# Expert weights of a block picked by VectorE instead of GpSimd, with a block table built without a scan

**Trace summary.** How to read it: one execution, slowest core, us unless ns; L and a number is a source line. 1 busy time by engine, 2 the same in 40 slices (tenths; PEclk the granted TensorE clock), 3 DMA queues, 4 the chain that set the end, 5 groups by cost and what they waited for, 6 DMA issues and landing times. The chain is left out here.

```text
span 2194.1 us, 33298 instructions
## 1 busy us (share of the span) xinstructions
PE 2054.7 (94%) x10408; PEld 965.8 (44%) x10409; DVE 1275.1 (58%) x1309; ACT 818.8 (37%) x1002; POOL 372.9 (17%) x376
## 2 busy tenths in 40 slices
PE   5999999989979999999999799957999999999997
PEld 1554454434433333333333355533444544444453
DVE  4974434410029898989888546665443544366562
ACT  3552322311125555555555322223333333354351
POOL 1000200000005444412452000002121211111111
PEclk9999999999989999999999899968999999999999
DMA  7322312151152444144511253317464846488863
GB/s 276 101 87 77 90 40 96 38 150 48 53 145 65 117 113 96 53 101 103 117 58 58 79 192 116 116 40 277 125 201 109 272 132 199 111 275 280 284 211 68
DMA packets 135314, 283.48 MB, mean 129 GB/s; under 512 B 12524, under 2 KB 45300, under 8 KB 135095
## 3 DMA queue, kind: packets, MB, share of 16 engines
q1 hardware_dynamic: 116784, 230.13, 33.0%
q0 software_dynamic: 12048, 43.60, 8.6%
q10 hardware_dynamic: 6390, 8.54, 1.1%
HBM read 218.93 MB, written 63.31 MB: 129 GB/s over the span
## 5 line engine op out<-in xcount | busy, mean ns | idle before, releaser
L1036 ACT ACTIVATE prob<-ring 128x1024 f32<-128x1024 f32 (+1 forms) x320 | 272.4, 894 | 199.6 <-PE ring L966 182.8
L1083 DVE TENSOR_TENSOR den<-den,prob 128x1024 f32<-128x1024 f32 (+3 forms) x256 | 325.8, 1273 | 33.4 <-ACT prob L1036 13.8
L980 PE MATMUL ops<-prob,v 128*64 128x512 f32 (+3 forms) x1280 | 272.3, 544 | 12.6 <-ACT prob L1036 8.2
L1725 ACT ACTIVATE act_g<-gps 128x512 f32<-128x512 f32 x40 | 23.9, 597 | 417.3 <-PE gps L1670 417.3
L1670 PE MATMUL gps<-o_hi,x_hi 128*128 x640 | 154.9, 386 | 10.7 <-DVE o_hi L1748 8.0
L1670 PE MATMUL ups<-o_lo,x_hi 128*128 x640 | 151.2, 379 | 0.0
L1638 POOL DMA_INDIRECT out_dram<-ys,idx_to x39 | 62.6, 1605 | 515.3 <-DVE ys L1781 431.1
L980 PEld LDWEIGHTS ops<-prob,v 128*64 128x64 f32 x1280 | 77.3, 136 | 144.9 <-issue 89.5
L465 PE MATMUL acc<-w_hi,u_hi 128*128 128x512 f16 x512 | 124.2, 387 | 0.0
L962 PE MATMUL ring<-t_lo,t_hi 128*128 128x512 f16 (+3 forms) x320 | 112.7, 355 | 10.9 <-PEq L87 10.9
L921 POOL TENSOR_TENSOR ada_sum<-ada_rows,cond 128x512 f32<-128x512 f32 x8 | 8.8, 1100 | 664.9 <-DMA ada_rows<-in_ada_w_dram 392.8
(11 more groups left out here) (321 smaller groups left out, 3509.9 us busy)
## 6 DMA issues: line engine op xcount, KB each, us to landing
t_hi<-in_moe_w_gate_dram SPq DMA_DIRECT2D x16, 2048.0 KB, 9.3
t_lo<-in_moe_w_up_dram SPq DMA_DIRECT2D x16, 2048.0 KB, 14.4
down_stage<-in_moe_w_down_dram SPq DMA_DIRECT2D x16, 2048.0 KB, 7.6
ada_rows<-in_ada_w_dram SPq DMA_DIRECT2D x64, 256.0 KB, 2.8
w_stage<-in_fox_w_in_dram SPq DMA_DIRECT2D x12, 1024.0 KB, 8.3
vt<-in_x_dram SPq DMA_DIRECT2D x16, 512.0 KB, 4.7
s_v<-vt ACTq DMA_DIRECT2D x32, 256.0 KB, 2.0
v<-s_v SPq DMA_DIRECT2D x8, 1024.0 KB, 12.1
```

What stands on the lines that cost most here:

```text
L980: mm = nc.tensor.matmul(ops[c % 2][rows, w0:CH], v[sl][:, j, rows], prob[i % NPROB][:, a, w0:CH], start=(j == 0), stop=(i == last_of[c]), ...
L1036: nc.scalar.activation(prob[n % NPROB][:, :, w0:CH], ring[r % NRING][:, :, w0:CH], ACT.Exp).then_inc(exp_done, 1)
L1083: nc.vector.tensor_tensor(d, d, pr, ALU.add).then_inc(den_step, 1)
```

**Starting point.**

- time, median of 3 runs: 2197.73 us (2195.95 to 2197.84)
- profiled execution: time, span: 2195.95 us, 2194.1 us
- TensorE matmul busy: 2054.7 us (94%)
- VectorE busy: 1275.1 us (58%)
- ScalarE busy: 818.8 us (37%)
- GpSimd busy: 372.9 us (17%)
- mean granted clock of TensorE: 0.969 of full
- share of the ended-last chain, by engine: PE 29%; DVE 1%; issue 1%; DMA 1%; ACT 1%

**Task.**

```python
u = rms_norm(h, norm_gain[i, 1]) * (1.0 + sc2) + sh2
h = h + g2 * moe_ffn(u, router_w, router_b, moe_w_gate[i], moe_w_up[i], moe_w_down[i])
...
    counts = jnp.bincount(e_flat, length=E)
    padded = (counts + MOE_BLOCK - 1) // MOE_BLOCK * MOE_BLOCK
    pad_end = jnp.cumsum(padded)
...
    blk_expert = jnp.minimum(jnp.searchsorted(pad_end, jnp.arange(NBK) * MOE_BLOCK, side='right'), E - 1)

    def run(args):
        xb, e = args
        hid = jax.nn.silu(xb @ w_gate[e]) * (xb @ w_up[e])
        return hid @ w_down[e]
...
    w = w / jnp.sum(w, axis=-1, keepdims=True)
    y = expert_dispatch(xt, eidx, w_gate, w_up, w_down)
    return jnp.einsum('tk,tkd->td', w.astype(u.dtype), y).reshape(B, S, D)
```

**Modification.** In `merge` the table is built in another way. Before, a block was compared with its neighbour (`same`), and a scan counted blocks within an expert. Now each block's expert start is the sum of the block counts of the experts that lie behind it (`own_first`), and the flag of row 1 is the number of experts whose first block (`first`) is this one. In `experts` the copy of a block's routing weight out of `xg` moves from GpSimd, just ahead of the next gather, to VectorE, as the last operation of the block before (`take_weight`), and once ahead of the loop. The gather of block b now waits at its head for the turn of block b - 2 and for its weight, also for the first blocks.

```diff
--- before.py
+++ after.py
@@ -1150,10 +1150,10 @@
         cnt_i = m.sb("cnt_i", [P, E], I32)
         nblk = m.sb("nblk", [P, E])
         ends = m.sb("ends", [P, E])
+        first = m.sb("first", [P, E])
         past = m.sb("past", [P, NBT, E], F16)
         own = m.sb("own", [P, NBT])
-        same = m.sb("same", [P, NBT])
-        within = m.sb("within", [P, NBT])
+        own_first = m.sb("own_first", [P, NBT])
         yps = [m.ps(f"yps{i}", [P, D]) for i in range(2)]
         tps = m.ps("tps2", [P, KT, P])
         rps = m.ps("rps", [P, 2, E])
@@ -1481,7 +1481,6 @@
                     nc.vector.scalar_tensor_tensor(out=w_lo[:, k], in0=stage[k], scalar=WS, in1=w_hi[:, k],
                                                    op0=ALU.mult, op1=ALU.subtract).then_inc(s["wo_lo_ready"], 1)
                 then(nc.vector.memset(tally[:, :], 0.0))
-                then(nc.vector.memset(same[:, 0:1], 0.0))
                 dve.wait_ge(rb_in, FROM + 16)
                 dve.wait_ge(s["iotas"], FROM + 8)
                 for t in range(TT):
@@ -1508,6 +1507,7 @@
                 then(ts(cnt_i[:, :], cnt_i[:, :], 7, None, ALU.arith_shift_right))
                 then(nc.vector.tensor_copy(nblk[:, :], cnt_i[:, :]))
                 then(nc.vector.tensor_tensor_scan(ends[:, :], K["ones"][:, 0:E], nblk[:, :], 0.0, ALU.mult, ALU.add))
+                then(tt(first[:, :], ends[:, :], nblk[:, :], ALU.subtract))
                 dve.wait_ge(s["other_ps"], FROM + 2)
                 then(ts(other_row[:, :], last_other[:, :], 0.0, None, ALU.is_equal))
                 then(tt(other_row[:, :], other_row[:, :], tps[:, KT // 2, 0:E], ALU.mult))
@@ -1521,14 +1521,18 @@
                 nc.vector.tensor_copy(table[:, 3, 0:1], ends[:, E - 1:E]).then_inc(s["token_ready"], 1)
                 then(tt(past[:, :, :], over(ends[:, :], NBT), spread(blk[:, :], E), ALU.is_le))
                 then(red(own[:, :], past[:, :, :], AX.X, ALU.add))
+                then(tt(past[:, :, :], past[:, :, :], over(nblk[:, :], NBT), ALU.mult))
+                then(red(own_first[:, :], past[:, :, :], AX.X, ALU.add))
                 then(ts(own[:, :], own[:, :], float(E - 1), None, ALU.min))
-                then(tt(same[:, 1:NBT], own[:, 1:NBT], own[:, 0:NBT - 1], ALU.is_equal))
                 then(nc.vector.tensor_copy(table[:, 0], own[:, :]))
-                then(ts(table[:, 1], same[:, :], -1.0, 1.0, ALU.mult, ALU.add))
                 then(ts(table[:, 2], table[:, 0], 1, None, ALU.bitwise_and))
-                then(nc.vector.tensor_tensor_scan(within[:, :], same[:, :], same[:, :], 0.0, ALU.mult, ALU.add))
-                then(stt(out=own[:, :], in0=own[:, :], scalar=float(E), in1=within[:, :], op0=ALU.mult, op1=ALU.add))
+                then(stt(out=own[:, :], in0=own[:, :], scalar=float(E), in1=blk[:, :], op0=ALU.mult, op1=ALU.add))
+                then(tt(own[:, :], own[:, :], own_first[:, :], ALU.subtract))
                 then(ts(table[:, 4], own[:, :], float(E * E - 1), None, ALU.min))
+                then(tt(past[:, :, :], over(first[:, :], NBT), spread(blk[:, :], E), ALU.is_equal))
+                then(red(own[:, :], past[:, :, :], AX.X, ALU.add))
+                then(nc.vector.tensor_copy(table[:, 1], own[:, :]))
+
 
 
 def experts(nc, source, K, dram, out):
@@ -1611,13 +1615,10 @@
             def _(pool):
                 def gather(b, p):
 
+                    since(pool, s["x_turned"], b - 1)
+                    since(pool, s["weight_ready"], b - 1)
                     column = entry(pool, 4, b, E * E - 1)
-                    if not isinstance(b, int) or b > 1:
-                        e = entry(pool, 0, b - 2, E - 1)
-                        pool.wait_ge(s["x_turned"], FROM + b - 1)
-                        nc.gpsimd.tensor_copy(weight[:, p:p + 1], xg[:, p, bass.ds(pool.snap(e + D), 1)]).then_inc(s["weight_ready"], 1)
                     nc.gpsimd.tensor_copy(idx[:, p:p + 1], token[:, bass.ds(column, 1)]).then_inc(s["idx_ready"], 1)
-                    since(pool, s["weight_ready"], b - 1)
                     pool.wait_ge(s["idx_ready"], FROM + b)
 
                     pool.sem_inc(s["idx_seen"], 1)
@@ -1777,11 +1778,17 @@
                         if not isinstance(b, int) or b > 2:
 
                             dve.wait_ge(y_out, b * 16 - 32)
-                        dve.wait_ge(s["weight_ready"], FROM + b)
                         nc.vector.scalar_tensor_tensor(out=ys[:, 1 - p], in0=yps[:, :], scalar=weight[:, 1 - p:2 - p], in1=mod2[:, 3],
                                                        op0=ALU.mult, op1=ALU.mult).then_inc(s["ys_ready"], 1)
+                        dve.wait_ge(s["ys_ready"], FROM + b)
+                    take_weight(b + 1, 1 - p)
+
+                def take_weight(b, p):
+                    e = entry(dve, 0, b, E - 1)
+                    nc.vector.tensor_copy(weight[:, p:p + 1], xg[:, p, bass.ds(dve.snap(e + D), 1)]).then_inc(s["weight_ready"], 1)
 
                 take_x(0, 0)
+                take_weight(0, 0)
                 for n, kind in enumerate(KINDS[:2]):
                     dve.wait_ge(K["first_hi"], FROM + n + 1)
                     nc.vector.scalar_tensor_tensor(out=w_lo[kind][:, 0:KT, :], in0=stage[kind], scalar=WS, in1=w_hi[kind][:, 0:KT, :],
```

**Effect.** Slower: a run takes 1.7% more time than it did.

| | before | changed |
|---|---|---|
| time, median | 2197.32 us | 2233.43 us (2233.15 to 2233.79) |
| ratio | | 1.0166, 95% interval 1.0148 to 1.0183 |
| profiled execution: time, span | 2195.95 us, 2194.1 us | 2233.38 us, 2231.6 us |
| TensorE matmul busy | 2054.7 us | 2068.5 us |
| VectorE busy | 1275.1 us | 1284.3 us |

The account below looks back on a forecast made before the run. TensorE was taken as packed in the expert stage, VectorE as alone on the path at the stage border; 3.7 + 0.6 + 0.6 - 1.4 + 0.6 = +4.1 us gave 2201.8 us, range 2199.0 to 2205.0.

Parts of the forecast that it names:

- The added table operations, +3.7 us: Merge stage's end, VectorE alone on path: four added operations some 4.0 us, two short 0.2, less about 0.7 dropped.
- The shorter first up transfer, -1.4 us: Border of the stages: third gather, 0.5 MB, waits for block 0's end, giving the 12.78 us up transfer back about 1.4.
- +0.6 us twice, for the weight reads around the first block: VectorE's table read and weight copy before the first low half, and again at block 0's end ahead of h_lo.
- +0.6 us for two stalls at the change of experts: Expert stage, where VectorE is on the path at a change of experts: two stalls may grow 0.3 us each.
- Later blocks lose nothing: Blocks after the first: VectorE's copy fits in front of h_lo, where it waits up to 5.1 us; no cost.
- The price of a read and a copy, 0.6 us: VectorE around block 0: a table entry's load of 0.31 us plus a copy, put at +0.6 us each time.

**Why the prediction was wrong.**

The main cause of the 36.1 us is one wait. Before it copies the next block's weight, VectorE now waits for its own `ys`, and its sequencer stops there. The four table reads behind the wait, 0.7 us each, then stand between `ys` and `h_lo` instead of being done while longer operations run. With that wait taken away, by giving each block's weight a column of its own, and the rest of the change kept, the kernel took 2198.91 us instead of 2233.43; with the wait and one idle table read put into the kernel before, and nothing else, it took 2228.91 us against 2196.55 for the kernel before beside it.

- **The added table operations, +3.7 us: right.** Four operations of 1.0 us were added, and three short ones, not two; from its first 816-element operation to its end the table took 7.80 us instead of 4.14. The new table alone, in the kernel before, measured +4.5 us of kernel time, with an interval from about 2.4 to 6.6 us. In the changed kernel's profile the expert stage nevertheless begins 0.6 us earlier than before: the table was begun 2.9 us earlier there (1475.84 and 1478.71 us), and from its end to the stage's first transposes it took 2.24 us instead of 3.65.
- **The shorter first up transfer, -1.4 us: right in kind, a little high.** With the third gather moved out from beside it (1520.34 instead of 1500.37 us) it went from 12.78 to 11.36 us. Over all profiles it took 12.38 to 12.78 us in the four kernels with the gather in its old place and 11.36 to 11.54 in the three with the new one, 1.1 us less in the mean.
- **+0.6 us twice, for the weight reads around the first block: too high.** In block 0 no `ys` exists and so no wait; the reads ran ahead. The first conversion started 0.06 us after the first copy (1490.12 and 1490.06), and `h_lo` 0.07 us after the second (1518.52 and 1518.45).
- **+0.6 us for two stalls at the change of experts: not there.** TensorE's two waits for a conversion of gate weights took 8.0 us together before and after.
- **"Later blocks lose nothing": this step failed.** The prediction put the copy into the idle time of VectorE in front of `h_lo`, up to 5.1 us long, and took it as there in every block. But the kernel before has 26 such waits and 39 `h_lo`: in the other 13 VectorE arrives late, from the conversions of 4.42 us each (and `ys`, but for the first), and has no idle time at all. TensorE waited in the first of these before the change too, 5.5 us; now it waits in all 13, 29.9 us in total.
- **The price of a read and a copy, 0.6 us: the wait was not costed.** The busy time of the copy is 0.15 us. The gap that the wait opens is 3.25 to 3.60 us in the twelve of those blocks that have a `ys`, since it also brings out three reads that were there before and were hidden. A sum of added instructions can't contain them.
- **TensorE's clock was left out.** The time splits in two: TensorE waits 24.4 us more for `h_lo` (29.9 less 5.5), and its matmuls are busy 13.8 us longer (2068.5 less 2054.7) at an unchanged number of 10408; together 38.2 us, against spans 37.5 us apart. Windows of the changed kernel show it, one ahead of such a wait and two right behind waits of 1.91 and 2.23 us (stretch, length, busy us of PE, PEld, DVE, ACT, POOL, then granted clock, DMA share, GB/s):

```profile
1583.00:1588.00 5.00, 5.00 (x31) 3.01 (x30) 4.59 (x2) 2.11 (x3) 0.00 (x0) 1.00 0.98 349
1592.00:1597.00 5.00, 5.00 (x24) 2.34 (x24) 1.27 (x2) 0.00 (x0) 0.37 (x2) 1.00 1.05 281
1645.00:1650.00 5.00, 5.00 (x16) 1.99 (x16) 1.23 (x2) 0.00 (x0) 0.03 (x1) 0.66 1.05 279
```

Behind the wait of 1.91 us the clock is granted in full (2.4 GHz) and 24 matmuls run in 5 us. Behind the one of 2.23 us the mean granted clock is 0.66, a mixture of 1.2 and 2.4 GHz, and 16 matmuls run. The down product that follows took 7.04 us in the chain there, and 5.18 us in blocks without a wait. Six of the twelve later waits (all but the first block's) were followed by such a slow product of 7.03 or 7.04 us, the other six by one of 5.35 us. The length of the wait alone does not say which: one of 1.96 us had a slow product behind it, one of 2.27 us had not. The Trainium skill, in "TensorE: Matmul & The Clock Gate", Part 1, says that the gate sets the clock by how busy the array has been; that the clock fell only behind waits agrees with it. With the wait moved behind one of the four reads all twelve took 5.35 us: that one read, 0.7 us of VectorE's sequencer per block, was worth 17.2 us of kernel time (2233.43 to 2216.24). In the profiles TensorE's wait is 10.2 us shorter (29.9 to 19.7) and its busy time in the expert stage 11.7 (691.6 to 679.9); against that, the run with the moved wait came to the stage 4.1 us later (first transposes at 1490.02 and 1485.88 us).

That the time could rise this far was in none of the prediction's cases. The range ended at 2205.0 us.

**What to carry to other kernels.**

When a change adds a wait on an engine for something that has only just been issued, list what its sequencer does behind that wait up to the next operation that another engine needs: table reads and branches there come out at full length, though no busy time grows. Set the times of a wait row against the number of instructions; the instances that do not wait are those without slack, and they decide. A buffer wide enough to need no wait (here one column per block) gave back 34.5 us, at the same work.

**What the runs showed of the hardware.**

A table read takes VectorE's sequencer some 0.7 us in all (pieces of 0.06, 0.31 and 0.20 us with short gaps). In the kernel before, the three reads of a block fell where they cost nothing: in a block behind the weight conversions they were done by 1583.1 us, ahead of a `ys` at 1587.19, and in one without conversions within the 4.91 us in which VectorE stood waiting for `h_hi` (1597.00 to 1599.00, ahead of an `h_lo` at 1602.46). From 1530 us on TensorE waited there for VectorE only twice, 8.0 us in total, both times for a weight conversion.

A wait that was not yet met held the table reads and register steps behind it, on a step of the sequencer (`ys` ended at 1590.27 us, the copy ran at 1590.41, the next read's long piece at 1590.68) and on an operation of the engine alike (`h_lo` started at 1602.46 us, the next step at 1602.48), whether the value waited for stood in a register or was a constant. A wait that was met already held nothing: with VectorE waiting only for its long finished copy, the kernel took 2198.91 us.
